# One 512-column pass per high weight tile in the two first MLP projections, and a VectorE addition of the two PSUM halves

## The chip, the cores and the metric

The kernel runs on one core of a Trainium2 chip. The metric is device time in microseconds: the median of three runs, 1468.08 us (1465.21 to 1468.5). Five engines share the work: TensorE (PE; its weight loads are listed apart as PEld), VectorE (DVE), ScalarE (ACT), GpSimd (POOL) and SyncE (SP), which issues the weight loads from HBM. Engines run on their own and meet at semaphores.

## The reference, cut to what matters

The program is a conv/SSM block followed by a two-layer block (gated delta rule, then gated linear attention), on 256 tokens of width 1024. Each of the two layers ends in an MLP with a squared ReLU, and the change is in its first product:

```python
def _sq_relu_mlp(h, w1, w2):
    a = jax.nn.relu(jnp.matmul(h, w1))      # (256 x 1024) @ (1024 x 4096)
    return jnp.matmul(a * a, w2)            # (256 x 4096) @ (4096 x 1024)
```

## The kernel before

Activations lie transposed: 128 channels on the partitions, the 256 tokens along the free axis. Every fp32 product is made of three products of rounded numbers: a value is split into a high part (`hi`, rounded to fp32r) and a low part (`lo`, the rest), and hi*hi + hi*lo + lo*hi are added up in PSUM.

**Tiling.** A section is one projection. `mlp1_0` and `mlp1_1` are the two first MLP projections, `mlp2_0` and `mlp2_1` the second ones that follow each of them. A section has blocks of 256 output columns; `mlp1` has 16. A block has two tiles `h` = 0, 1 of 128 columns, so `mlp1` has 32 tiles, which I write (block, h). A tile takes 8 slices of 128 input channels.

**TensorE**, in `pe_block`, does for each tile 8 times the pair `whi` x `HH` (line 629) and `whi` x `HL` (line 630), each with 256 moving columns and each with a weight load of its own, and then 8 times `wlo` x `HH` (line 633). The tile's sum stands in one of four PSUM banks `acc[:, q]`, of whose 512 columns 256 are used. Blocks 0 and 1 run in `pe_early` and block 2 in `pe_first`, with other code.

**Weights.** SP loads a block into one of four `raw` slots. ACT rounds each tile to `whi` (`split_hi`, line 482), DVE subtracts to get `wlo` (`split_lo`, line 492). There are four `whi` and four `wlo` slots, so a tile's slot comes free when TensorE is done with the tile four before it.

**The order on ACT and DVE** is written out in `split_section`: in step b both engines first split the two tiles of block b+1, and then take the two tiles of block b out of PSUM (`evac`). An engine works its list strictly in order. In `mlp1` the evacuation on ACT is `relu`: ReLU from PSUM to `TMP` (line 1737) and its square, rounded, to `HIDH` (line 1740). The evacuation on DVE is `lo`: the square again, `TMQ` (line 2414), and `HIDL = TMQ - HIDH` (line 2415). `TMP` and `TMQ` have four places each. ACT waits for DVE only through `hid_lo`, which lets it run four tiles ahead.

**POOL** does in this stretch `third` (the `wlo` of block 2), `norm_pool`, and `pool_shift` (line 792), eight additions `X + NR` that DVE's residual sums in `mlp2` need. After `pool_shift` of layer 0 it builds masks (lines 1351 and 1358) for the second mixer.

Of the kernel before, what the change touches and what calls it, by code (L numbers as in the profile page):

```python
# [13 lines left out]

F32 = mybir.dt.float32
F32R = mybir.dt.float32r
I32 = mybir.dt.int32
ALU = mybir.AluOpType
ACT = mybir.ActivationFunctionType
# [25 lines left out]
def ds(a, n):  # L45
    return bass.ds(a, n)
# [30 lines left out]
class Section:  # L77


    def __init__(self, name, src, nb, kts=(KT,), lo="vector"):  # L80
        self.name, self.src, self.nb, self.kts = name, src, nb, list(kts)
        self.lo = lo
        self.flat = False
        self.chunks = len(self.kts)


def program(nc, a, out):
# [46 lines left out]
    for k in ("conv_b", "conv_a", "xbc", "z", "g", "conv_out", "ssm_out", "w_out", "ffn_in", "ffn_down", "a_qkv", "mlp1_0",  # L134
              "mlp2_0", "mlp1_1", "mlp2_1"):
        SEC[k].flat = True
    EARLY = {"ffn": "ffn_in", "final": "a_qkv", "ln1_0": "mlp1_0", "ln2_0": "b_qk", "ln1_1": "mlp1_1"}
    NORM_OF = {s: n for n, s in EARLY.items()}
    MIX_LOAD = {("xbc", 4): 16, ("xbc", 6): 17, ("z", 6): 18, ("z", 7): 19}
# [65 lines left out]
    with ExitStack() as ctx:  # L205
# [3 lines left out]

        def at(name, tile, shape, dt=F32):  # L210
            return nc.alloc_sbuf_tensor_at(name, shape, dt, offset=base + int(tile * TILE))
# [4 lines left out]
        def sem(name):  # L216
            return ctx.enter_context(nc.semaphore(name))
# [3 lines left out]
        wlo = at("wlo", 48, [P, 4, KT, P], F32R)  # L221
        X = at("X", 64, [P, DT, T])
        H = at("H", 72, [P, DT, T])
        HH = at("HH", 80.125, [P, DT, T], F32R)
        HL = at("HL", 88.125, [P, DT, T], F32R)
        maskf = at("maskf", 96.125, [P, 3 * P])
        maskb = at("maskb", 97.625, [P, 3 * P])
        slo = at("slo", 99.125, [P, 2 * P])
# [298 lines left out]
        def tile_done(eng, s, b, h):  # L527

            eng.wait_ge(w_used, 2 * b + s.t0 + h + 5)
# [67 lines left out]
        def pe_block(pe, s, rhs, free=None, ready=None):  # L597

            def body(b, u, last, j, only=(0, 1)):
                k = kt_of(s, u)  # L600
                if s.name in NORM_OF and b < 2:
                    if b:
                        pe_early(pe, NORM_OF[s.name])
                    return
                if ready and b == (2 if s.name in NORM_OF else 0):
                    pe_first(pe, s, rhs, ready, b, u, j)
                    return
                k0 = sum(s.kts[:u % s.chunks])
                first, final = u % s.chunks == 0, (u + 1) % s.chunks == 0
                for h in only:  # L610
                    if s.name in NORM_BEFORE and last and h == 1:
                        pe_parts(pe, NORM_BEFORE[s.name])
                    tt = 2 * b + s.t0 + h
                    pe.wait_ge(hi_ready, tt + 1)
                    if first:
                        if free:
                            free(b, u, h, j)
                        elif s.name == "g":
                            pe.wait_ge(acc_free, 2 * b + s.o0 + h + 3)
                        elif s.chunks == 1:  # L620
                            pe.wait_ge(acc_free, 2 * b + s.o0 + h + 1)
                        elif s.chunks == 2:
                            pe.wait_ge(acc_free, 4 * j + s.o0 + u // 2 * 2 + h + 1)
                        else:
                            pe.wait_ge(acc_free, 2 * j + s.o0 + h + (1 if s.flat else 3))
                    slot, q = (s.t0 + 2 * u + h) % 4, out_slot(s, u, h, j)
                    for i in range(k):
                        hh, hl = rhs(k0 + i)
                        pe.matmul(acc[:, q, 0:T], whi[:, slot, i], hh, start=first and i == 0, stop=False)  # L629
                        pe.matmul(acc[:, q, 0:T], whi[:, slot, i], hl, start=False, stop=False)  # L630
                    pe.wait_ge(raw_used, 2 * (b + s.w0) + h + 1)
                    for i in range(k):
                        m = pe.matmul(acc[:, q, 0:T], wlo[:, slot, i], rhs(k0 + i)[0], start=False,  # L633
                                      stop=final and i == k - 1)
                    m.then_inc(w_used, 1)
            return body

        def hrhs(k):
            return HH[:, k], HL[:, k]
# [148 lines left out]
        def pool_shift(pool, name):  # L788
            pool.wait_ge(n_std, STDS_SHIFT[name])
            pool.wait_ge(full_ok, FULL[name] - 8)  # L790
            for k in range(DT):
                pool.tensor_tensor(X[:, k], X[:, k], NR[:, 0], ALU.add).then_inc(full_ok, 1)
# [327 lines left out]
        def par_col(name, i=0):  # L1120
            return lambda k: pc(name, i + k)
# [66 lines left out]
        mod1_ok, mod3_ok = sem("mod1_ok"), sem("mod3_ok")  # L1188
        ysq, ysum, ystd, yn, yhi, ylo = (sem(k) for k in ("ysq", "ysum", "ystd", "yn", "yhi", "ylo"))
        mg_ok = sem("mg_ok")  # L1190
        hid_lo = sem("hid_lo")
        mask2 = sem("mask2")
        yz_ok, hid_ok = sem("yz_ok"), sem("hid_ok")
        qkv_ok, ba_p, bet_ok, qkn_ok = (sem(k) for k in ("qkv_ok", "ba_p", "bet_ok", "qkn_ok"))
# [74 lines left out]
        def _(pool):  # L1269
# [25 lines left out]
            def third(name):  # L1295

                s = SEC[EARLY[name]]
                pool.wait_ge(raw_used, 2 * (s.w0 + 2))
                for h in range(2):
                    split_lo(pool, s, 2, 2, h)  # L1300
# [32 lines left out]
            for g in range(2):  # L1333
                for lv in range(7):
                    for u in range(2):
                        l = 2 * g + u
                        pool.wait_ge(at_ok, l + 1)
                        if lv >= 2:
                            pool.wait_ge(p_p, 14 * g + 2 * (lv - 2) + u + 1)
                        if lv == 2:  # L1340
                            pool.wait_ge(xy_ok, 12 * g + u + 1)
                        mask = gm[:, lv]
                        mask = bass.AP(tensor=mask.tensor, offset=mask.offset, ap=[mask.ap[0], [0, 4], [1, P]])
                        pool.tensor_tensor(AM[u][:, lv % 2].rearrange("p (s c) -> p s c", s=4), ATT[u][:], mask,  # L1344
                                           ALU.mult).then_inc(am_ok, 1)
            third("ln1_0")
            norm_pool(pool, "ln1_0", par_col("ln1_b"), X)
            pool_shift(pool, "ln1_0")

            def keep(v, cm, base_, pattern):  # L1350
                c.link(pool.affine_select(out=v, in_=v.bitcast(F32), compare_op=ALU.is_ge, fill=0.0, base=base_,
# [28 lines left out]

            third("ln1_1")
            norm_pool(pool, "ln1_1", par_col("ln1_b", 8), X)
            pool_shift(pool, "ln1_1")


        @block.scalar
        def _(act):
# [342 lines left out]
            def mlp(k):  # L1730
                s = SEC[f"mlp1_{k}"]

                def relu(b, u, h, j):
                    q = (2 * u + h) % 4
                    evac_ready(act, s, b, h)
                    act.wait_ge(hid_lo, 2 * b + 32 * k + h + 1)
                    act.activation(TMP[:, q], acc[:, out_slot(s, u, h), 0:T], ACT.Relu, bias=evac_bias(s, b, u, h))\  # L1737
                       .then_inc(acc_free, 1)
                    act.wait_ge(acc_free, 2 * b + s.o0 + h + 5)
                    act.activation(HIDH[:, ds(2 * b + h, 1)], TMP[:, q], ACT.Square).then_inc(evac_a, 1)  # L1740
                def centre(b):
                    if b == 3:
                        act_shift(act, f"ln1_{k}")
                split_section(act, split_hi, s, relu, extra=centre)
                if k == 0:
                    small_hi(2, ws3)
                split_section(act, split_hi, SEC[f"mlp2_{k}"], None, extra=last_act(act) if k else early_act(act, "ln2_0"))
                norm_act(act, f"ln2_{k}", par_col("ln2_b", 8 * k), X if k else None)
# [106 lines left out]
        def _(v):  # L1855
# [551 lines left out]
            def mlp(k):  # L2407
                s = SEC[f"mlp1_{k}"]

                def lo(b, u, h, j):  # L2410
                    q = (2 * u + h) % 4
                    i = 2 * b + h
                    v.wait_ge(evac_a, EV[s.name] + 2 * b + h + 1)
                    c.link(v.tensor_tensor(TMQ[:, q], TMP[:, q], TMP[:, q], ALU.mult))  # L2414
                    v.tensor_tensor(HIDL[:, ds(i, 1)], TMQ[:, q], HIDH[:, ds(i, 1)].bitcast(F32), ALU.subtract)\
                     .then_inc(hid_lo, 1)
                split_section(v, split_lo, s, lo, c, 8)
                s2 = SEC[f"mlp2_{k}"]
                if k == 0:
                    small_lo(2, ws3)  # L2420
                v.wait_ge(full_ok, FULL[f"ln1_{k}"])
                split_section(v, split_lo, s2, residual(s2, None),
                              **(dict(extra=last_dve(v, c)) if k else early_dve(v, c, "ln2_0")))
                norm_dve(v, c, f"ln2_{k}", par_col("ln2_g", 8 * k), par_col("ln2_b", 8 * k))
# [624 lines left out]
```

## Time and profile before

| what | value |
|---|---|
| median of three runs | 1468.08 us |
| the profiled execution: span from first to last instruction | 1462.3 us |
| time around the span (median less span) | 5.8 us |
| PE busy | 1386.1 us, 95% |
| PEld busy | 1349.0 us, 92% |
| DVE busy | 1010.8 us, 69% |
| ACT busy | 775.5 us, 53% |
| POOL busy | 391.7 us, 27% |

The shares are means over many stages. A matmul's own duration in the records (0.28 us) is longer than the distance from one start to the next, because matmuls are pipelined: what counts is the distance between starts. The profile is of a single execution, so sums are made against its span, with the 5.8 us around it left as they are.

### The profile page before, as it was taken

The numbers are of one execution on the slowest core, as the hardware profiler recorded it, in microseconds if no ns is written. First come the engines' busy times: TensorE is split into PE (matmuls) and PEld (weight loads), VectorE is DVE, ScalarE is ACT, GpSimd is POOL, SyncE is SP. The second block draws the span as 40 slices with busy tenths as digits, with TensorE's granted clock in tenths as the row PEclk, the third lists the DMA queues.
The fourth block names the chain that finished last, engine by engine and source line by source line (L and its number), as shares of the span: only waits on it lengthen the run. The fifth ranks groups of instructions, "written<-read, shape, count | busy, mean of one in ns | idle before, by whom it ended". The sixth has DMA issues, their size and how long they took to land.

```text
span 1462.3 us, 27094 instructions
## 1 busy us (share of the span) xinstructions
PE 1386.1 (95%) x10999; PEld 1349.0 (92%) x10999; DVE 1010.8 (69%) x1790; ACT 775.5 (53%) x1221; POOL 391.7 (27%) x344
## 2 busy tenths in 40 slices
PE   4899999999999999999998899999999998999997
PEld 4899998989999999999988789999998997999996
DVE  5878899857587765679475568965466566986444
ACT  3534465577474443656763546654355744766343
POOL 1046784312510000038471401760007000320000
PEclk9899999999999999989999999999999999999998
DMA  9965663224556645745310004555554411465540
GB/s 352 378 210 178 190 213 116 87 94 163 177 202 231 218 150 162 221 116 173 101 44 1 1 30 145 173 179 197 176 170 124 138 58 59 148 199 184 191 144 29
DMA packets 202488, 223.86 MB, mean 153 GB/s; under 512 B 7608, under 2 KB 197723, under 8 KB 200317
## 3 DMA queue, kind: packets, MB, share of 16 engines
q1 hardware_dynamic: 201072, 220.67, 46.3%
q8 instruction: 87, 1.43, 0.4%
q10 hardware_dynamic: 1293, 1.47, 0.3%
q14 instruction: 36, 0.29, 0.1%
HBM read 221.07 MB, written 1.05 MB: 152 GB/s over the span
## 4 chain that ended last, share of the span: by engine, by line
PE 79%; DVE 10%; ACT 6%; issue 2%; POOL 1%; DMA 1%; SPq 0%; ACTq 0%; DVEq 0%; POOLq 0%
PE acc L629 19%; PE acc L630 19%; PE acc L633 19%; DVE pm L2011 2%; PE acc L730 1%; DVE wlo L492 1%; PE acc L576 1%; PE acc L577 1%; DMA XIN<-in_x 1%; ACT whi L482 1%; PE acc L583 1%; DVE ADA2B L1868 1%; PE acc L737 1%; PE acc L2826 1%; PE acc L2822 1%
## 5 line engine op out<-in xcount | busy, mean ns | idle before, releaser
L482 ACT ACTIVATE whi<-raw 128x1024 fp32r<-128x1024 f32 (+2 forms) x380 | 381.0, 1031 | 210.1 <-PE acc L633 197.3
L492 DVE TENSOR_TENSOR wlo<-raw,whi 128x1024 fp32r<-128x1024 f32 (+2 forms) x288 | 337.7, 1202 | 160.0 <-ACT whi L482 157.1
L492 POOL TENSOR_TENSOR wlo<-raw,whi 128x1024 fp32r<-128x1024 f32 x92 | 227.7, 2495 | 758.5 <-ACT whi L482 662.6
L629 PE MATMUL acc<-HH,whi 128*128 128x256 f32 x1664 | 414.9, 287 | 2.2 <-DVE XBC L2025 2.2
L630 PE MATMUL acc<-HL,whi 128*128 128x256 f32 x1664 | 411.2, 285 | 0.0
L629 PEld LDWEIGHTS acc<-HH,whi 128*128 128x128 f32 x1664 | 318.9, 192 | 6.1 <-issue 3.6
L630 PEld LDWEIGHTS acc<-HL,whi 128*128 128x128 f32 x1664 | 319.2, 192 | 0.3 <-issue 0.2
L633 PE MATMUL acc<-HH,wlo 128*128 128x256 f32 x1664 | 233.0, 283 | 0.3 <-POOL wlo L492 0.3
L633 PEld LDWEIGHTS acc<-HH,wlo 128*128 128x128 f32 x1664 | 213.8, 190 | 0.5 <-POOL wlo L492 0.5
L629 PE MATMUL acc<-HIDH,whi 128*128 128x256 f32 x688 | 170.0, 284 | 1.9 <-issue 1.0
L630 PE MATMUL acc<-HIDL,whi 128*128 128x256 f32 x688 | 169.2, 283 | 0.0
L629 PEld LDWEIGHTS acc<-HIDH,whi 128*128 128x128 f32 x688 | 132.0, 192 | 2.5 <-issue 2.4
L630 PEld LDWEIGHTS acc<-HIDL,whi 128*128 128x128 f32 x688 | 132.0, 192 | 0.1
L633 PE MATMUL acc<-HIDH,wlo 128*128 128x256 f32 x688 | 98.2, 283 | 0.0
L633 PEld LDWEIGHTS acc<-HIDH,wlo 128*128 128x128 f32 x688 | 89.5, 192 | 0.0
L2011 DVE SCALAR_TENSOR_TENSOR pm<-UP,par,pm 128x256 f32<-128x256 f32 x156 | 66.3, 479 | 0.0
L1344 POOL TENSOR_TENSOR AM<-ATT,gm 128x512 f32<-128x512 f32 x28 | 38.4, 1395 | 59.1 <-DVE ATT L2335 41.0
L1737 ACT ACTIVATE TMP<-acc 128x256 f32<-128x256 f32 x56 | 21.5, 384 | 58.8 <-PE acc L633 56.3
L2025 DVE SCALAR_TENSOR_TENSOR GB<-acc,par,GB 128x254 f32<-128x254 f32 (+1 forms) x96 | 45.2, 481 | 8.1 <-ACT GB L1595 5.6
L2414 DVE TENSOR_TENSOR TMQ<-TMP 128x256 f32<-128x256 f32 x64 | 29.4, 459 | 29.0 <-ACT HIDH L1740 28.9
L2025 DVE SCALAR_TENSOR_TENSOR XBC<-acc,par,XBC 128x255 f32<-128x255 f32 (+2 forms) x72 | 34.1, 477 | 10.6 <-ACT XBC L1434 10.0
L1700 ACT ACTIVATE M<-XYT 128x512 f32<-128x512 f32 x24 | 15.4, 640 | 39.2 <-DVE XYT L2360 33.8
(573 smaller groups left out, 2498.2 us busy)
## 6 DMA issues: line engine op xcount, KB each, us to landing
raw<-in_mlp_w SPq DMA_DIRECT2D x64, 1024.0 KB, 5.3
raw<-in_w_in SPq DMA_DIRECT2D x36, 1024.0 KB, 5.3
raw<-in_w_ffn_in SPq DMA_DIRECT2D x22, 1024.0 KB, 5.1
raw<-in_a_w_in SPq DMA_DIRECT2D x16, 1024.0 KB, 5.7
raw<-in_b_w_in SPq DMA_DIRECT2D x12, 1024.0 KB, 5.2
ADR<-in_w_ada_ffn SPq DMA_DIRECT2D x8, 1024.0 KB, 10.4
raw<-in_w_ssm_out SPq DMA_DIRECT2D x8, 1024.0 KB, 5.3
raw<-in_w_ffn_down SPq DMA_DIRECT2D x8, 768.0 KB, 4.8
```

The lines of the kernel that those rows point to most:

```text
L482: act.activation(whi[:, (s.t0 + 2 * u + h) % 4, 0:k], raw[:, place(s, b, u) % 4, 0:k, h * P:h * P + P], ACT.Copy).then_inc(hi_ready, 1)
L492: v.tensor_tensor(wlo[:, slot, 0:k], raw[:, place(s, b, u) % 4, 0:k, h * P:h * P + P], whi[:, slot, 0:k].bitcast(F32), ALU.subtract).then_ ...
L576: pe.matmul(acc[:, q, 0:T], whi[:, slot, i], rhs(i)[0], start=i == 0, stop=False)
L629: pe.matmul(acc[:, q, 0:T], whi[:, slot, i], hh, start=first and i == 0, stop=False)
L630: pe.matmul(acc[:, q, 0:T], whi[:, slot, i], hl, start=False, stop=False)
L633: m = pe.matmul(acc[:, q, 0:T], wlo[:, slot, i], rhs(k0 + i)[0], start=False, stop=final and i == k - 1)
L1344: pool.tensor_tensor(AM[u][:, lv % 2].rearrange("p (s c) -> p s c", s=4), ATT[u][:], mask, ALU.mult).then_inc(am_ok, 1)
L1700: act.activation(natural(M2[u], 1 << lv), alternate(XYT[u], 1 << lv), ACT.Copy).then_inc(m2_ok, 1)
L1737: act.activation(TMP[:, q], acc[:, out_slot(s, u, h), 0:T], ACT.Relu, bias=evac_bias(s, b, u, h))\
L2011: c.tick(v.scalar_tensor_tensor(ACC[:, i] if w_ == CW - 1 else sum_, src, wt, sums.get(i, sum_), ALU.mult, ALU.add))
L2025: ins = v.scalar_tensor_tensor(d_, x_, pc(w, i + 24 * tap), d_, ALU.mult, ALU.add)
L2414: c.link(v.tensor_tensor(TMQ[:, q], TMP[:, q], TMP[:, q], ALU.mult))
```

## The change

Sections `mlp1_0` and `mlp1_1` are marked `wide`. For their blocks 3 to 15 (26 tiles in each layer):

- `HH` and `HL` become the two halves of one tensor `HX`, and one matmul of 512 moving columns takes the place of the pair. Columns 0 to 255 of the bank hold hi*hi (and then lo*hi, still 256 columns), columns 256 to 511 hold hi*lo.
- DVE adds the two halves with a `tensor_reduce` from PSUM to `TMP`, and squares the ReLU in one operation, `TMQ = max(TMP, 0) * TMP`.
- ACT only copies (rounds) `TMQ` to `HIDH`, and waits for DVE's square to do so.
- POOL takes over `HIDL = TMQ - HIDH`: six tiles ahead of `pool_shift`, twenty behind it.

```diff
+    for k in ('mlp1_0', 'mlp1_1'):
+        SEC[k].wide = True
...
-        HH = at("HH", 80.125, [P, DT, T], F32R)
-        HL = at("HL", 88.125, [P, DT, T], F32R)
+        HX = at("HX", 80.125, [P, 2, DT, T], F32R)
+        HH, HL = HX[:, 0], HX[:, 1]
...
                         hh, hl = rhs(k0 + i)
+                        if s.wide:
+                            pe.matmul(acc[:, q].rearrange("p (a t) -> p a t", a=2), whi[:, slot, i], pair(s, k0 + i),
+                                      start=first and i == 0, stop=False)
+                            continue
...
+            def hidden_low(k, b0, b1):
+                for i in range(2 * b0, 2 * b1):
+                    pool.wait_ge(evac_a, EV[f"mlp1_{k}"] + i + 1)
+                    pool.tensor_tensor(HIDL[:, i], TMQ[:, i % 4], HIDH[:, i].bitcast(F32), ALU.subtract).then_inc(hid_lo, 1)
             third("ln1_0")
             norm_pool(pool, "ln1_0", par_col("ln1_b"), X)
+            hidden_low(0, 3, 6)
             pool_shift(pool, "ln1_0")
+            hidden_low(0, 6, 16)
...
                 def relu(b, u, h, j):
                     q = (2 * u + h) % 4
+                    if s.wide and b > 2:
+                        act.wait_ge(hid_sq, 26 * k + 2 * b + h - 5)
+                        act.activation(HIDH[:, ds(2 * b + h, 1)], TMQ[:, q], ACT.Copy).then_inc(evac_a, 1)
+                        return
...
+                    if s.wide and b > 2:
+                        tile_done(v, s, b, h)
+                        if b == 3:
+                            v.wait_ge(acc_free, s.o0 + i + 4)
+                        halves = acc[:, out_slot(s, u, h)].rearrange("p (a t) -> p t a", a=2)
+                        v.tensor_reduce(TMP[:, q], halves, X_AXIS, ALU.add).then_inc(acc_free, 1)
+                        v.wait_ge(acc_free, s.o0 + i + 5)
+                        v.wait_ge(hid_lo, 32 * k + i + 1)
+                        v.scalar_tensor_tensor(TMQ[:, q], TMP[:, q], 0.0, TMP[:, q], ALU.max, ALU.mult).then_inc(hid_sq, 1)
+                        return
```

The same two `hidden_low` calls stand around `pool_shift` of layer 1.

On **DVE** in the middle of `mlp1_0`, before: the low parts of a block's two weight tiles, then the two evacuations of the block ahead, which wait for ACT's `HIDH` (`evac_a`); then the next block.

```order
L492 TENSOR_TENSOR wlo<-raw,whi 128x1024 [waits hi_ready,w_used,landed0]
L492 TENSOR_TENSOR wlo<-raw,whi 128x1024 [waits hi_ready,w_used]
L2414 TENSOR_TENSOR TMQ<-TMP 128x256 [waits evac_a]
L2415 TENSOR_TENSOR HIDL<-TMQ,HIDH 128x256 [waits vchain]
L2414 TENSOR_TENSOR TMQ<-TMP 128x256 [waits evac_a]
L2415 TENSOR_TENSOR HIDL<-TMQ,HIDH 128x256 [waits vchain]
```

The same place now; line numbers have moved, and `w_used` is TensorE's word that a tile is done.

```order
L496 TENSOR_TENSOR wlo<-raw,whi 128x1024 [waits hi_ready,w_used,landed0]
L496 TENSOR_TENSOR wlo<-raw,whi 128x1024 [waits hi_ready,w_used]
L2444 TENSOR_REDUCE TMP<-acc 128x256 [waits w_used]
L2447 SCALAR_TENSOR_TENSOR TMQ<-TMP 128x256 [waits hid_lo,acc_free]
L2444 TENSOR_REDUCE TMP<-acc 128x256 [waits w_used]
L2447 SCALAR_TENSOR_TENSOR TMQ<-TMP 128x256 [waits hid_lo,acc_free]
```

The evacuation no longer waits for ACT but for TensorE; the subtraction has left the engine.

On **ACT** at the same place, before: two roundings of weight tiles, then ReLU and square of the two tiles of the block ahead.

```order
L482 ACTIVATE whi<-raw 128x1024 [waits w_used,landed0]
L482 ACTIVATE whi<-raw 128x1024 [waits w_used]
L1737 ACTIVATE TMP<-acc 128x256 [waits hid_lo,w_used]
L1740 ACTIVATE HIDH<-TMP 128x256 [waits acc_free]
L1737 ACTIVATE TMP<-acc 128x256 [waits hid_lo,w_used]
L1740 ACTIVATE HIDH<-TMP 128x256 [waits acc_free]
```

And now, two blocks of it; `hid_sq` counts DVE's squares.

```order
L486 ACTIVATE whi<-raw 128x1024 [waits w_used,landed0]
L486 ACTIVATE whi<-raw 128x1024 [waits w_used]
L1759 ACTIVATE HIDH<-TMQ 128x256 [waits hid_sq] x2
L486 ACTIVATE whi<-raw 128x1024 [waits w_used,landed1]
L486 ACTIVATE whi<-raw 128x1024 [waits w_used]
L1759 ACTIVATE HIDH<-TMQ 128x256 [waits hid_sq] x2
```

Four operations of a block have become two, and these two wait for DVE, with the next block's roundings behind them on ACT.

## Rows read from the trace of the kernel before

**Rows 1.** The page: busy time of the engines; the chain that ended last.

```profile
PE 1386.1 (95%) x10999; PEld 1349.0 (92%) x10999; DVE 1010.8 (69%) x1790; ACT 775.5 (53%) x1221; POOL 391.7 (27%) x344
...
PE 79%; DVE 10%; ACT 6%; issue 2%; POOL 1%; DMA 1%; SPq 0%; ACTq 0%; DVEq 0%; POOLq 0%
```

**Rows 2.** Windows: length, busy PE, PEld, DVE, ACT, POOL, clock, DMA share, GB/s.

```profile
930.00:998.00 68.00, 67.77 (x572) 67.57 (x570) 52.38 (x73) 41.90 (x73) 40.92 (x68) 1.00 0.59 187
...
1140.00:1262.00 122.00, 109.01 (x846) 104.44 (x846) 83.70 (x171) 70.10 (x117) 0.00 (x0) 1.00 0.30 97
1283.00:1351.00 68.00, 68.00 (x576) 68.00 (x575) 52.11 (x75) 42.21 (x73) 8.48 (x8) 1.00 0.59 186
```

**Rows 3.** Timeline, PE, one tile of `mlp1_1`: start, duration, what, count.

```profile
1299.95 0.28 PE L629 MATMUL acc<-HH,whi 128*128 128x256 f32 x1
...
1301.85 1.12 PE L633 MATMUL acc<-HH,wlo 128*128 128x256 f32 x8
1302.80 0.28 PE L629 MATMUL acc<-HH,whi 128*128 128x256 f32 x1
```

**Rows 4.** Timeline, PE, plain fp32 matmuls of 256 columns outside the change.

```profile
723.59 3.62 PE L2757 MATMUL pm<-SQX,maskf 128*128 128x256 f32 x16
```

**Rows 5.** Timeline, ACT and DVE, one block of `mlp1_1`; brackets: idle before, releaser.

```profile
1300.57 0.42 ACT L1740 ACTIVATE HIDH<-TMP 128x256 fp32r<-128x256 f32 x1
...
1300.89 1.99 ACT L482 ACTIVATE whi<-raw 128x1024 fp32r<-128x1024 f32 x2
...
1301.01 0.43 DVE L2414 TENSOR_TENSOR TMQ<-TMP 128x256 f32<-128x256 f32 x1 [1.42 <-ACT HIDH L1740]
...
1302.06 2.36 DVE L492 TENSOR_TENSOR wlo<-raw,whi 128x1024 fp32r<-128x1024 f32 x2 [0.17 <-ACT whi L482]
...
1304.34 0.42 DVE L2414 TENSOR_TENSOR TMQ<-TMP 128x256 f32<-128x256 f32 x1
```

**Rows 6.** Groups by line and shape, whole span: count, busy us, mean ns, idle.

```profile
L2011 DVE SCALAR_TENSOR_TENSOR pm<-UP,par,pm 128x256 f32<-128x256 f32 x156 | 66.3, 479 | 0.0
...
L2493 DVE COPY SS<-pm 128x256 f32<-128x256 f32 x4 | 1.7, 420 | 0.0
...
L1892 DVE COPY par<-pm 128x512 f32<-128x512 f32 x1 | 0.7, 682 | 0.0
...
L1351 POOL TENSOR_SCALAR_AFFINE_SELECT W<-W 128x64 fp32r<-128x64 f32 x64 | 34.5, 539 | 4.4
```

**Rows 7.** Timeline, a hand-over from DVE to a waiting ACT.

```profile
906.37 0.41 DVE L1070 SCALAR_TENSOR_TENSOR NR<-pm,NR 128x256 f32<-128x256 f32 x1
...
906.82 0.51 ACT L1019 ACTIVATE NR<-NR,sc 128x256 f32<-128x256 f32 x1 [2.15 <-DVE NR L1070]
```

**Rows 8.** POOL's additions alone (groups, 1123 to 1127), then DVE beside them (timeline).

```profile
L792 POOL TENSOR_TENSOR X<-X,NR 128x256 f32<-128x256 f32 x6 | 4.2, 725 | 0.5 <-POOL W L1377 0.5
...
930.65 8.49 POOL L792 TENSOR_TENSOR X<-X,NR 128x256 f32<-128x256 f32 x8 [6.07 <-ACT NR L784]
...
931.64 3.38 DVE L492 TENSOR_TENSOR wlo<-raw,whi 128x1024 fp32r<-128x1024 f32 x2
934.95 0.96 DVE L2414 TENSOR_TENSOR TMQ<-TMP 128x256 f32<-128x256 f32 x1
...
938.47 2.94 DVE L492 TENSOR_TENSOR wlo<-raw,whi 128x1024 fp32r<-128x1024 f32 x2
```

**Rows 9.** Timeline, layer 0: tile (3,1), DVE and ACT behind it, and block 1 of `mlp2_0`.

```profile
928.31 1.11 PE L633 MATMUL acc<-HH,wlo 128*128 128x256 f32 x8
...
929.42 0.42 DVE L2414 TENSOR_TENSOR TMQ<-TMP 128x256 f32<-128x256 f32 x1
...
930.20 0.37 ACT L784 ACTIVATE NR<-pm 128x256 f32<-128x256 f32 x1
930.46 2.00 ACT L482 ACTIVATE whi<-raw 128x1024 fp32r<-128x1024 f32 x2
...
1007.25 1.06 ACT L482 ACTIVATE whi<-raw 128x1024 fp32r<-128x1024 f32 x1 [1.88 <-PE acc L633]
...
1008.91 1.12 PE L633 MATMUL acc<-HIDH,wlo 128*128 128x256 f32 x8
```

More of the change, by code:

```diff
@@ L15 @@
 F32 = mybir.dt.float32
+X_AXIS = mybir.AxisListType.X
 F32R = mybir.dt.float32r
@@ L83, in __init__ @@
         self.flat = False
+        self.wide = False
         self.chunks = len(self.kts)
@@ L636, in pe_block, with pair @@
             return body
+        def pair(s, k):
+            return HX[:, :, k]
         def hrhs(k):
@@ L1190, in program @@
         mg_ok = sem("mg_ok")
-        hid_lo = sem("hid_lo")
+        hid_lo, hid_sq = sem("hid_lo"), sem("hid_sq")
         mask2 = sem("mask2")
@@ L1382, in _ @@
             norm_pool(pool, "ln1_1", par_col("ln1_b", 8), X)
+            hidden_low(1, 3, 6)
             pool_shift(pool, "ln1_1")
+            hidden_low(1, 6, 16)
         @block.scalar
```

## The prediction

> **What bounds the kernel now.** I read the page first: PE is busy 95% of the span and carries 79% of the chain that ended last [rows 1]. Then the windows of the two stretches that the change touches: PE is busy 67.77 us of 68 in the first layer and 68.00 of 68 in the second, at the full clock, while DVE is busy some 52 us and ACT some 42 [rows 2]. So TensorE sets the time there, and no engine keeps it waiting. Then the timeline of one tile: from one tile's first matmul to the next one's it is 2.85 us for 24 matmuls, 118.7 ns each [rows 3]; a block of two tiles takes 5.70 us. Last, ACT and DVE in that timeline. DVE waits 1.42 us for ACT once a block, and the order of both is loose: ACT's ReLU waits for TensorE and only for a `hid_lo` of four tiles ago [rows 5].
>
> **TensorE: what goes.** Of the 24 matmuls of a wide tile, 16 become 8 of 512 columns. The trace has none of these. The nearest row is plain fp32 of 256 columns: 16 of them take 3.62 us with the last one's 0.38, that is (3.62-0.38)/15 = 216 ns from start to start, one weight load each [rows 4]. The upper bound is two of the old ones, 237 ns (no gain). I take 216: a pair saves 21 ns, 8 pairs x 52 tiles = 416, so 8.9 us, and a tile would take 2.68 us, a block 5.36. That would be the gain if TensorE stayed the bound.
>
> **The new loop.** The order listing shows what else moves. ACT's copy of tile (b,1) now waits for DVE's square of that tile. Behind that copy in ACT's list stand the two roundings of block b+2; DVE's two `wlo` of block b+2 wait for these; and behind them in DVE's list stand the two evacuations of block b+1, whose last square releases ACT's next copy. So once a block a ring is closed, and TensorE has no part in it. Its length L, from the end of one block's last square to the next one's:
>
> - DVE's end to ACT's start: 906.37+0.41 to 906.82, 0.04 us [rows 7].
> - ACT's copy, to the start of the next rounding: 1300.57 to 1300.89, 0.32 [rows 5]; the square of that row stands for the copy, same size and places.
> - Start of the rounding to start of `wlo`: 1300.89 to 1302.06, 1.17; the two `wlo` up to the next operation: 1302.06 to 1304.34, 2.28 [rows 5].
> - First evacuation of the next block. The trace has no `tensor_reduce`. It reads 512 elements from PSUM and writes 256. The nearest row is the copy of 512 elements from PSUM, 0.68; if the output set the price it would be 0.42; if the strided read cost twice as much per element, 0.42 + 3 x 0.26 = 1.20 [rows 6]. I take 0.68, since every element must be read. Then 0.03 to 0.04 for the wait on its own result (1301.01+0.43 to the next operation), and the square at 66.3/156 = 0.43 from start to start [rows 6]. Sum 1.15.
> - Second evacuation, to the square's end: 0.68 + 0.04 + 0.48 = 1.20.
>
> Together 6.16 us, already over the 5.36 that TensorE would need and over the 5.70 it needs now. DVE has gained work (2.30 us a block for 1.7), but what counts is that the ring is in series.
>
> **POOL beside DVE.** POOL's subtraction reads two SBUF operands, as its additions at line 792 do: 0.725 us alone. Beside such additions DVE's square of `TMP` takes 0.96 instead of 0.42, and a pair of `wlo` 3.38 or 2.94 instead of 2.36 [rows 5, 8]. POOL starts on tile (b,0) when ACT's copy of it is done, about 0.5 us behind DVE's square of it, and DVE's second square is ready about 0.18 us later, with 0.55 of POOL's 0.72 still to go. Bounds: 0 and 0.54 (0.96-0.42); I take 0.54 x 0.55/0.72 = 0.41, as most of the overlap is there. The subtraction of (b,1) falls into DVE's wait for ACT and costs nothing. So L = 6.57. The page SBUF — State Buffer of the Trainium skill, section on the two separate sides, says that the port pair of DVE and GpSimd is a lock held for the whole instruction, the later one blocking. By that rule the square would wait all of 0.55, L would be 6.71 and the total 1493; the rows show both engines slowed beside each other, and can't tell the two apart.
>
> **Sum for one layer.** P is the end of tile (3,1), 928.31+1.11 = 929.42 [rows 9].
> - DVE comes out of its two `wlo` at 929.42 and finds both tiles of block 3 done; two evacuations, 1.15+1.20+0.41 = 2.76.
> - ACT's one `NR` operation stands in the first turn: 930.20 to 930.46, 0.26 [rows 9].
> - 12 turns, from block 3 to block 15: 12 x 6.57 = 78.8.
> - `pool_shift`, now behind block 5: a pair of `wlo` +1.02, a square +0.54, and the subtractions held up behind it beside the next pair, +0.58 [rows 8]; 2.2 in all, between 0 and 3.
> - From the last square to the end of block 1 of `mlp2`, whose weights are rounded behind the last copy: 0.04+0.32+1.06 for ACT [rows 9], then two tiles, 5.70, and 0.2 of start and end: 7.3.
>
> That is P+91.4. Before, that block ends at 1008.91+1.12 = 1010.03, P+80.6 [rows 9]. So 10.8 us are lost in a layer; from there on ACT does not wait for DVE in `mlp2` and TensorE is the bound again, so nothing is given back. The second layer has the same code and the same windows [rows 2]. Two layers: 21.5. Span 1462.3 + 21.5 = 1483.8; with the 5.8 us around it **1490**.
>
> **What costs nothing.** ACT loses two ReLUs and two squares a block, but it then waits. POOL's masks (34.5 us of selections, [rows 6]) come after `mlp1_0` instead of within it, and have the 16 blocks of `mlp2_0` as cover; without that the next section's third block would wait for them. DVE's wait for `hid_lo` is four tiles back, two turns, 13 us, against 8.49 us of `pool_shift` [rows 8]. SP's list is unchanged, and its loads are asked for four blocks ahead. Breaking even needs L = (80.6-7.3-2.2-0.26-2.76)/12 = 5.67.
>
> **Rivals.**
> 1. TensorE stays the bound: faster. It needs a ring of about 5.4 to 5.6 us. With a `tensor_reduce` at 0.42 and POOL out of the way, L = 6.16-0.52 = 5.64 and a layer loses 1.83+0.26+67.7+7.3-80.6 = -3.5: 1461; with no ring at all 1459. For it speaks that 0.42 is a real row, against it that POOL's beside-cost is one too. The page TensorE: Matmul & The Clock Gate, section Back-to-back issue gap, gives N/2.4 + 2.5 ns, by which a pair would save 2.6 ns, 1.1 us in all, and this rival would be no change at 1467; the 118.7 ns of [rows 3] stand against its 109. Chance 0.10.
> 2. Nothing measurable, 1465 to 1471: a short reduce with POOL's share partly paid, or a full one (L = 6.16 gives 1474 without POOL) with some overlap I have not seen. Chance 0.08.
> 3. The strided read costs double: 1.20 instead of 0.68, L = 7.61, 24 us in a layer, 1517. No row for it. Chance 0.08.
> 4. TensorE, now idle 1.2 us in each turn, falls to 1.2 GHz: a block would take 10.7, some 130 us more. In the stretch 1140 to 1262 PE is busy 109.01 of 122 us and the clock reads 1.00 [rows 2]. Chance 0.02.
>
> That the change does not do what it says (no fewer matmuls) the order listing excludes.
>
> **How the numbers follow.** The forecast has 0.72, and its own range goes from 1474 (POOL costs nothing) to about 1503 (a reduce of 0.9). The range that leaves out no more than 0.2 takes in rival 2 and leaves out 1, 3 and 4: 1465 to 1506. A measurement of this kernel can tell about 0.2% from no change. Faster: rival 1, 0.10. Same: 0.08. Slower: 0.72+0.08+0.02 = 0.82.
>
> **What would show it.** In the profile after: PE idle of about 1.2 us once a block in both `mlp1` stretches, ended by ACT's `whi` or DVE's `wlo`; ACT idle before its copy, ended by DVE's square; about 6.6 us from one block to the next; `tensor_reduce` at 0.68; the second square of a block near 0.9 and the first near 0.48. It is wrong if blocks come every 5.4 us with PE busy throughout, or if the reduce reads 0.42 or 1.2.

## The result, and the profile after

The changed kernel takes 1496.68 us (median; 1491.81 to 1500.65, 4 runs), the kernel before beside it 1466.64 us (1461.27 to 1468.5, 4 runs): ratio 1.0207, 95% interval 1.0189 to 1.0225. It is slower by 30 us, where 1490 was forecast, some 23 more than before. The profiled execution has a span of 1494.9 us against 1462.3.

The page of the changed kernel, busy time and the chain, answers to [rows 1]:

```profile
PE 1398.0 (94%) x10583; PEld 1338.3 (90%) x10583; DVE 1031.5 (69%) x1790; ACT 755.6 (51%) x1169; POOL 425.8 (28%) x396
...
PE 64%; DVE 20%; ACT 7%; issue 5%; DMA 2%; POOL 1%; SPq 0%; DVEq 0%; ACTq 0%; POOLq 0%
```

TensorE does 416 matmuls fewer, but its share of the chain fell from 79% to 64%, and DVE's rose from 10% to 20%: the ring has joined the path. The windows of the changed kernel (columns as in [rows 2]): the ring in the first layer, the end of `mlp1_0`, the first tile of `mlp2_0`, the ring in the second layer:

```profile
961.00:1008.00 47.00, 43.31 (x239) 36.72 (x237) 35.19 (x43) 19.70 (x30) 10.97 (x16) 1.00 0.53 168
1008.00:1013.10 5.10, 0.29 (x4) 0.12 (x2) 4.10 (x6) 2.16 (x3) 0.88 (x2) 0.91 0.34 107
1013.10:1018.50 5.40, 5.40 (x25) 5.40 (x26) 3.94 (x4) 2.62 (x4) 4.38 (x6) 0.50 0.49 172
...
1330.00:1377.00 47.00, 43.27 (x237) 36.65 (x237) 35.61 (x44) 19.52 (x30) 11.03 (x15) 1.00 0.53 167
```

PE was busy nearly throughout in [rows 2]; now it is idle 3.7 of 47 us while the ring turns. The next two lines were not in the forecast: for 5.1 us between the two projections TensorE hardly works, and then it runs the next 5.4 us at a granted clock of 0.50, that is 1.2 of 2.4 GHz.

One turn of the ring, from the timeline of the changed kernel (start, duration, what; in brackets the idle time ahead and its releaser):

```profile
963.45 2.36 DVE L496 TENSOR_TENSOR wlo<-raw,whi 128x1024 fp32r<-128x1024 f32 x2 [1.53 <-ACT whi L486]
...
965.73 0.68 DVE L2444 TENSOR_REDUCE TMP<-acc 128x256 f32<-128x512 f32 x1
...
966.29 2.03 PE L634 MATMUL acc<-HX,whi 128*128 128x512 f32 x8
966.45 0.42 DVE L2447 SCALAR_TENSOR_TENSOR TMQ<-TMP 128x256 f32<-128x256 f32 x1
966.79 0.68 DVE L2444 TENSOR_REDUCE TMP<-acc 128x256 f32<-128x512 f32 x1
966.90 0.42 ACT L1759 ACTIVATE HIDH<-TMQ 128x256 fp32r<-128x256 f32 x1 [2.64 <-DVE TMQ L2447]
967.40 0.74 POOL L1362 TENSOR_TENSOR HIDL<-TMQ,HIDH 128x256 fp32r<-128x256 f32 x1 [4.21 <-ACT HIDH L1759]
967.51 0.91 DVE L2447 SCALAR_TENSOR_TENSOR TMQ<-TMP 128x256 f32<-128x256 f32 x1
...
968.45 0.42 ACT L1759 ACTIVATE HIDH<-TMQ 128x256 fp32r<-128x256 f32 x1 [1.13 <-DVE TMQ L2447]
968.77 1.99 ACT L486 ACTIVATE whi<-raw 128x1024 fp32r<-128x1024 f32 x2
...
969.87 2.12 PE L634 MATMUL acc<-HX,whi 128*128 128x512 f32 x8 [0.60 <-ACT whi L486]
969.95 2.36 DVE L496 TENSOR_TENSOR wlo<-raw,whi 128x1024 fp32r<-128x1024 f32 x2 [1.53 <-ACT whi L486]
```

Read it as a circle: DVE's two `wlo` (963.45), reduce and square of the first tile, reduce and square of the second, ACT's copy (968.45), two roundings (968.77), and DVE's next `wlo` at 969.95, 6.50 us after the last. ACT, DVE and TensorE all wait somewhere in each turn; DVE waits 1.53 us for ACT, and ACT waits 2.64 us for DVE's first square and 1.13 us for its second.

The end of `mlp1_0` in the changed kernel, timeline. Tile (15,1) ends at 1008.24:

```profile
1007.14 1.10 PE L641 MATMUL acc<-HX,wlo 128*128 128x256 f32 x8
...
1012.27 0.68 DVE L2444 TENSOR_REDUCE TMP<-acc 128x256 f32<-128x512 f32 x1
...
1012.99 0.90 DVE L2447 SCALAR_TENSOR_TENSOR TMQ<-TMP 128x256 f32<-128x256 f32 x1
...
1013.05 0.55 PE L637 MATMUL acc<-HIDH,whi 128*128 128x256 f32 x1 [4.81 <-DVE TMP L2444]
...
1016.60 1.91 PE L641 MATMUL acc<-HIDH,wlo 128*128 128x256 f32 x8
```

`mlp2_0` starts only at 1013.05, 4.81 us after TensorE was done, and the row names what it waited for: DVE's last `tensor_reduce`. Its first tile then needs 5.46 us (to 1018.51). At the same place in the kernel before, timeline:

```profile
998.29 0.36 PE L629 MATMUL acc<-HIDH,whi 128*128 128x256 f32 x1 [0.52 <-issue]
...
1000.27 1.12 PE L633 MATMUL acc<-HIDH,wlo 128*128 128x256 f32 x8
```

There the wait was 0.52 us and the first tile took 3.10 (998.29 to 1001.39).

### The profile page after: what moved, and what is told of

It is laid out like the page before. It is cut to its first block, busy times and chain, and to the rows that moved or that the text cites. A ratio compares the mean times of both kernels' runs of the same rounds, so it can differ in the third digit from the quotient of the medians.

```text
span 1494.9 us, 26266 instructions
## 1 busy us (share of the span) xinstructions
PE 1398.0 (94%) x10583; PEld 1338.3 (90%) x10583; DVE 1031.5 (69%) x1790; ACT 755.6 (51%) x1169; POOL 425.8 (28%) x396
## 4 chain that ended last, share of the span: by engine, by line
PE 64%; DVE 20%; ACT 7%; issue 5%; DMA 2%; POOL 1%; SPq 0%; DVEq 0%; ACTq 0%; POOLq 0%
PE acc L637 15%; PE acc L641 15%; PE acc L638 15%; DVE wlo L496 6%; ACT whi L486 3%; DVE pm L2037 2%; DVE TMP L2444 2%; DVE TMQ L2447 2%; DMA ADR<-in_w_ada_mix 1%; DVE ADA2B L1894 1%; PE acc L580 1%; DMA raw<-in_w_in 1%; PE acc L581 1%; PE acc L2862 1%; PE pm L3004 1%
## 5 line engine op out<-in xcount | busy, mean ns | idle before, releaser
L637 PE MATMUL acc<-HX,whi 128*128 128x256 f32 x1248 | 313.7, 289 | 2.2 <-DVE XBC L2051 2.2
L638 PE MATMUL acc<-HX,whi 128*128 128x256 f32 x1248 | 309.9, 286 | 0.0
L637 PEld LDWEIGHTS acc<-HX,whi 128*128 128x128 f32 x1248 | 240.0, 192 | 6.1 <-issue 3.6
L638 PEld LDWEIGHTS acc<-HX,whi 128*128 128x128 f32 x1248 | 241.0, 193 | 0.3 <-issue 0.2
L641 PE MATMUL acc<-HX,wlo 128*128 128x256 f32 x1664 | 234.7, 284 | 0.4 <-POOL wlo L496 0.4
L641 PEld LDWEIGHTS acc<-HX,wlo 128*128 128x128 f32 x1664 | 219.2, 191 | 5.5 <-POOL wlo L496 0.6
L637 PE MATMUL acc<-HIDH,whi 128*128 128x256 f32 x688 | 173.1, 288 | 10.5 <-DVE TMP L2444 9.6
L634 PE MATMUL acc<-HX,whi 128*128 128x512 f32 x416 | 109.0, 404 | 12.6 <-ACT whi L486 12.6
L634 PEld LDWEIGHTS acc<-HX,whi 128*128 128x128 f32 x416 | 75.6, 191 | 30.1 <-ACT whi L486 15.8
L1759 ACT ACTIVATE HIDH<-TMQ 128x256 fp32r<-128x256 f32 x52 | 21.7, 418 | 109.0 <-DVE TMQ L2447 109.0
L1362 POOL TENSOR_TENSOR HIDL<-TMQ,HIDH 128x256 fp32r<-128x256 f32 x52 | 40.1, 772 | 122.7 <-ACT HIDH L1759 122.7
```

What stands on the lines that cost most here:

```text
L634: pe.matmul(acc[:, q].rearrange("p (a t) -> p a t", a=2), whi[:, slot, i], pair(s, k0 + i), start=first and i == 0, stop=False)
L1362: pool.tensor_tensor(HIDL[:, i], TMQ[:, i % 4], HIDH[:, i].bitcast(F32), ALU.subtract).then_inc(hid_lo, 1)
```

## The experiments

### TensorE's part taken back

Lines 634 and 635, the rest as changed:

```diff
-  pe.matmul(acc[:, q].rearrange("p (a t) -> p a t", a=2), whi[:, slot, i], pair(s, k0 + i), ...)
+  pe.matmul(acc[:, q, 0:T], whi[:, slot, i], hh, start=first and i == 0, stop=False)
+  pe.matmul(acc[:, q, T:2 * T], whi[:, slot, i], hl, start=False, stop=False)
```

> The changed kernel, with TensorE's part undone: in the wide blocks 16 matmuls of 256 columns again (whi x HH into the lower, whi x HL into the upper half of the bank), all else as changed. Theory (the ring ACT copy, two roundings, two wlo, two evacuations, 6.50 us a block, sets the pace): no difference from the changed kernel, 1495 to 1499 us. Rival (the 512-column matmuls, or DVE reading a bank's two halves beside them, cost the time): most of the loss goes, 1466 to 1480.

Measured: 1498.57 us (1496.38 to 1500.46), ratio 1.0225 (1.0210 to 1.0240). The table of TensorE's waits (total us, times, longest) in this kernel:

```profile
PE acc L634 <- ACT whi L486: 10.8, 16, 1.9
...
PE acc L637 <- DVE TMP L2444: 9.5, 2, 4.7
```

The same table of the changed kernel:

```profile
PE acc L634 <- ACT whi L486: 12.6, 16, 2.0
...
PE acc L637 <- DVE TMP L2444: 9.6, 2, 4.8
```

With the old matmuls the loss is the same, and so are the places of the waits. What the matmuls do does not matter while the ring sets the time; the loss lies in the rest of the change, the new evacuation and its order.

### The ring opened

In each step ACT rounds the weights of block b+1 and then copies the hidden tiles of block b-1, not of block b, so that each copy stands one block later in its list:

```diff
+  if s.wide and split is split_hi and b > 2:
+      for b_ in ([b - 1] if b > 3 else []) + ([b] if last else []):
+          for h in range(2):
+              evac(b_, b_ % 4, h, b_ // 4)
-  if evac and (u + 1) % s.chunks == 0:
+  elif evac and (u + 1) % s.chunks == 0:
```

> The changed kernel, with one thing of its order: in the wide blocks ACT copies the hidden tiles of block b-1, not b, behind the rounding of block b+1, so that no rounding stands behind a copy that waits for DVE's square of the block TensorE has just done. Same operations, same number. Theory (the ring): it is open, DVE has 4.6 us of work a block plus up to 1 beside POOL, TensorE is the bound again with blocks of 5.62 us: 1464 to 1470, no PE idle in the middle of the sections. Rival (the work itself, DVE's 683 ns reduces and POOL's subtractions beside it, is too much): blocks stay near 6.5 us, above 1488.

Measured: 1467.77 us (1462.62 to 1470.59, 12 runs), ratio 1.0009 (0.9996 to 1.0021). The windows of this kernel, one in each layer's ring and one over the head of `mlp2_1`:

```profile
929.00:997.00 68.00, 68.00 (x389) 59.37 (x388) 67.13 (x76) 33.94 (x48) 31.21 (x31) 1.00 0.59 190
1290.00:1350.00 60.00, 60.00 (x343) 52.37 (x342) 59.31 (x64) 30.47 (x43) 29.73 (x30) 1.00 0.59 189
1350.00:1368.00 18.00, 16.16 (x110) 15.40 (x110) 12.25 (x14) 6.90 (x10) 3.41 (x4) 0.91 0.54 179
```

TensorE is busy without a gap again, so the place of ACT's two copies a block is what closed the ring, and 29 of the 30 us go with it. The wait at the head of `mlp2` has shrunk with the ring, so the 29 us hold its part too. DVE does the same work as in the changed kernel, and is now busy 67.13 of 68 us: DVE's added work alone did not make the loss, but it leaves nothing to spare. At the head of `mlp2` TensorE still waits, 1.86 us in the first layer and 1.84 in the second, where part of the first tile then ran at half the clock as well; that is about what the wide matmuls save.

### The wait at the head of `mlp2` dropped

`pe_section` waits at its head until every bank of the section before has been read. The two `mlp2` sections join the list that has no such wait; each bank still has its own:

```diff
-  if s.name not in NORM_OF and s.name not in ("xbc", "ssm_out", "w_out", "b_r"):
+  if s.name not in NORM_OF and s.name not in ("xbc", "ssm_out", "w_out", "b_r", "mlp2_0", "mlp2_1"):
       pe.wait_ge(acc_free, s.o0 + 4)
```

> The changed kernel without the wait at the head of mlp2 for all PSUM banks of mlp1 to be read (acc_free, section's start + 4); the wait of each tile for its own bank stays. Theory (that wait took 4.8 us of PE in each layer, and the TensorE clock fell to 0.50 in it, 2.6 us more): TensorE does block 0 of mlp2 inside the ring's last turn, about 6 us less in each layer, 1483 to 1487. Rival (the head of mlp2 is bound by the hidden low parts from POOL or by the rounded weights): 1494 or more.

Measured: 1487.26 us (1486.14 to 1488.52), ratio 1.0148 (1.0134 to 1.0163), 9.4 us less than the changed kernel; the gain is slightly below the expected range. The timeline of this kernel, first tile (3,1) of `mlp1_0` and then the head of `mlp2_0` to the end of its block 1, and a window:

```profile
931.95 1.11 PE L641 MATMUL acc<-HX,wlo 128*128 128x256 f32 x8
...
1009.49 1.10 PE L641 MATMUL acc<-HX,wlo 128*128 128x256 f32 x8
1011.25 0.35 PE L637 MATMUL acc<-HIDH,whi 128*128 128x256 f32 x1 [0.66 <-POOL HIDL L1362]
...
1022.91 1.12 PE L641 MATMUL acc<-HIDH,wlo 128*128 128x256 f32 x8
```

```profile
1005.00:1020.00 15.00, 13.57 (x96) 12.47 (x95) 12.25 (x15) 7.47 (x12) 5.21 (x8) 1.00 0.43 142
```

The wait of 4.81 us is gone, the clock stays at 1.00, and 0.66 us for POOL's `HIDL` has come in its place. So this one wait, which cost 0.52 us before, carried about a third of the loss, the fall of the clock behind it included.

### The wide matmuls alone

The 512 columns stay, the evacuation is the old one and reads only the lower 256 columns; POOL's two `hidden_low` calls are out, as DVE subtracts again.

> TensorE's part alone: 512-column matmuls as changed, but the evacuation of the kernel before (ACT ReLU and square, DVE square and subtraction) which reads only the lower 256 columns; the product high x low of these 26 tiles a layer is thus left out of the result. Theory from the profile after (232 ns from start to start against 2 x 118.7): 5 ns x 416 = 2.2 us less than before, 1463 to 1466. The prediction's price (216 ns): 8.9 us less, 1456 to 1459. Third: no gain at all, 1466 to 1468.

Measured: 1464.14 us (1461.28 to 1465.28, 12 runs), ratio 0.9987 (0.9978 to 0.9996): 1.9 us less than the kernel before. PE is busy 68.00 of 68 us from 929 to 997. With nothing in its way the change to TensorE brings 2 us, not 8.9.

### POOL's subtraction taken away

A fill of `HIDL` with zero stands in its place; it takes 0.31 us and reads nothing:

```diff
-  pool.tensor_tensor(HIDL[:, i], TMQ[:, i % 4], HIDH[:, i].bitcast(F32), ALU.subtract).then_inc(hid_lo, 1)
+  pool.memset(HIDL[:, i].bitcast(F32), 0.0).then_inc(hid_lo, 1)
```

> The changed kernel, with POOL writing zeros to HIDL in place of its subtraction (the low part of the hidden activations of these tiles is left out), at the same places and with the same semaphores. Theory (POOL's two SBUF reads hold up DVE's second square of each block, 0.91 us instead of 0.42): a turn of 6.0 us instead of 6.50, 12 turns and a little of pool_shift in two layers, 12 to 15 us less than the changed kernel, 1481 to 1486; second square at 0.42. Rival (the 0.91 is from something else, as ACT writing beside it): no change, 1495 to 1499.

Measured: 1483.22 us (1480.63 to 1486.93), ratio 1.0114 (1.0095 to 1.0132), 13.5 us less than the changed kernel. DVE and POOL in the timeline of this kernel, one turn:

```profile
965.98 0.68 DVE L2444 TENSOR_REDUCE TMP<-acc 128x256 f32<-128x512 f32 x1
...
967.63 0.32 POOL L1362 MEMSET HIDL<- 128x256 f32 x1 [4.64 <-ACT HIDH L1759]
967.76 0.42 DVE L2447 SCALAR_TENSOR_TENSOR TMQ<-TMP 128x256 f32<-128x256 f32 x1
...
971.99 0.68 DVE L2444 TENSOR_REDUCE TMP<-acc 128x256 f32<-128x512 f32 x1
```

The second square takes 0.42 instead of 0.91, and the turn, from one first reduce (965.98) to the next (971.99), 6.01 instead of 6.50 us. POOL's share is 0.49 us a turn, 24 turns, 11.8 us, and with `pool_shift`'s turn about what was measured. The fill is shorter than the subtraction and reads nothing, and the run changes both; but for 0.19 us (967.76 to 967.95) it lay beside the square and did not lengthen it. Without POOL's subtraction the kernel still loses 16 us to the one before.

### TensorE kept busy through the wait

To see what the half clock costs apart from the wait, 20 plain matmuls into an unused bank were put ahead of `mlp2`, and then 10:

```diff
+  keep_busy(pe, 20)        # the second kernel: 10
   pe.wait_ge(hid_lo, 32 * k + 24 + 4)
   pe_section(pe, SEC[f"mlp2_{k}"], hidrhs, after=last_hidden)
```

> The changed kernel with 20 idle-time matmuls (plain fp32, 256 columns, 216 ns each, into a PSUM bank that nobody reads there) between mlp1 and mlp2 of each layer, where PE waits 4.8 us. Theory (the first tile of mlp2 took 5.4 us instead of 2.88 because the granted clock had fallen to 0.50 in the wait): the clock stays at 1.00, some 2.7 us less in each layer, 1490 to 1493, although work is added. Rival (the tile was slow because of its operands, or of POOL beside it): no change or slower, 1496 to 1500.

Measured: 1500.85 us (1496.32 to 1502.32), ratio 1.0235 (1.0219 to 1.0251), no gain. The timeline of this kernel says why:

```profile
1005.24 8.80 PE L700 MATMUL pm<-maskf 128*128 128x256 f32 x40
1013.69 0.47 PE L637 MATMUL acc<-HIDH,whi 128*128 128x256 f32 x1
```

The 20 calls were 40 matmuls and took 8.80 us, longer than the wait of 4.81 that they were to fill. The clock did stay at 1.00, but `mlp2` started 8.29 us behind tile (15,1) instead of 4.81, 3.5 us late; the time alone could not tell the two apart. Hence the half of it:

> The changed kernel with 10 plain matmuls into an unused bank between mlp1 and mlp2, where it had 20 in the run before this one; there the 20 took 8.80 us, longer than the 4.81 us that TensorE waits, so the first mlp2 tile came late though the clock stayed at 1.00 and its tile lasted 2.88 us. Ten take about 4.4 us and end inside the wait. Theory: TensorE does not fall to half its clock, the first mlp2 tile lasts 2.9 instead of 5.46 us, and ends about 7.8 us behind mlp1's last tile instead of 10.27; 2.5 us a layer, 5 us in all: 1491 to 1492 against 1496.7. Rival: the clock falls all the same, or the time falls by under 1 us, and the 2.6 us of the first mlp2 tile then have another cause than TensorE's standing still.

Measured: 1490.58 us (1488.08 to 1492.89), ratio 1.0165 (1.0152 to 1.0179), 6.1 us less than the changed kernel. The timeline of this kernel, first tile (3,1) of `mlp1_0` and then the filler to the end of block 1 of `mlp2_0`, and a window:

```profile
928.67 1.11 PE L641 MATMUL acc<-HX,wlo 128*128 128x256 f32 x8
...
1007.19 4.48 PE L700 MATMUL pm<-maskf 128*128 128x256 f32 x20
1012.15 0.36 PE L637 MATMUL acc<-HIDH,whi 128*128 128x256 f32 x1 [0.48 <-issue]
...
1022.76 1.12 PE L641 MATMUL acc<-HIDH,wlo 128*128 128x256 f32 x8
```

```profile
1007.00:1015.00 8.00, 7.52 (x47) 6.68 (x47) 5.83 (x8) 4.23 (x7) 2.88 (x5) 1.00 0.56 189
```

TensorE still waits for the same reduce, but works meanwhile; the clock reads 1.00 and the first `mlp2` tile ends 7.89 us behind tile (15,1) instead of 10.27. That is 2.4 us a layer from the clock, 4.7 in all, at work that computes nothing; the last 1.4 of the 6.1 us are not placed.

### Both edits, and their control

The ring opened and the head wait dropped, in the changed kernel:

> The reordered copies and the dropped wait at the head of mlp2 together. Theory: ring open, PE never waits at the head of mlp2 for DVE's last reduce (about 1 us a layer): 1462 to 1468, the same as the kernel before within 0.2%, or a little less. Rival (something else of the change keeps a cost): 1470 or more.

Measured: 1459.66 us (1458.72 to 1460.91, 5 runs), ratio 0.9952 (0.9939 to 0.9964): faster than both kernels, and below the range that was expected. Its windows in the two rings and over the head of `mlp2_0`:

```profile
929.00:997.00 68.00, 68.00 (x391) 59.42 (x390) 67.17 (x74) 33.18 (x47) 33.15 (x32) 1.00 0.58 186
1279.00:1347.00 68.00, 68.00 (x391) 59.41 (x391) 67.17 (x74) 33.17 (x47) 32.40 (x32) 1.00 0.58 186
997.00:1005.00 8.00, 8.00 (x69) 8.00 (x68) 6.85 (x9) 4.94 (x7) 5.58 (x7) 1.00 0.44 138
```

And the kernel before with the head wait dropped and nothing else:

> The kernel before, with the one wait at the head of the two mlp2 sections dropped (the wait for every bank of mlp1 to be read). It tells how much of the gain of the version with both edits belongs to the changed kernel and how much to that wait. Theory: in the kernel before the wait held TensorE for 0.52 us and the first mlp2 tile ended 3.62 us behind the last of mlp1; with both edits it ended 2.87 us behind, so the wait is worth 0.75 us in each layer: 1.5 us, some 1465 against 1466.6. The rest of the 7 us that both edits gained (26 wide tiles x 0.037 = 1.0 us a layer, and what lies between the layers) then belongs to the wide matmuls. Rival: the wait alone is worth 5 us or more, because a drop of the clock goes with it; then the time is below 1462 and the wide matmuls bring about 1 us a layer at most.

Measured: 1464.51 us (1459.27 to 1467.23, 11 runs), ratio 0.9988 (0.9977 to 0.9998): the wait was worth 1.8 us in the kernel before. So about 5 of the 7 us that both edits gain come with the change; by the two intervals it is 2 to 9. In the traces, from tile (3,1) to the end of the second `mlp2` tile the kernel before takes 74.86 us (929.42 to 1004.28) and the one with both edits 73.19 (929.29 to 1002.48): 1.67 a layer, 3.3 in both, of which 0.75 a layer is the head wait and 0.9 the wide matmuls. The other 3.7 us are not settled. The profile of before shows a stretch of 3.4 us at clock 0.50 at 1126.8, between the layers, that the other lacks, and 1.9 us of the difference lie between the layers; one profile of each doesn't tell whether this is the rule. Single profiles differ that much where the code is the same: the kernel before ends tile (3,1) at 929.42, and without the head wait, which only comes later, at 932.63.

## Why the prediction was right, and where its size was off

**The mechanism** was the one forecast: ACT's copy, the roundings, the `wlo` and the evacuations in a ring without TensorE. Opening that ring gave back all but 1 us, and taking TensorE's part back changed nothing.

**The ring's length**, 6.57 forecast, is 6.50: 0.03 + 0.32 for the copy (968.42 to 968.77), 1.18 to the `wlo` (969.95), 2.28 for these, 1.06 for the first evacuation (965.73 to 966.79) and 1.63 for the second (966.79 to 968.42). The two DVE lines in the changed kernel, all their operations (min, median, max ns):

```profile
L2444 DVE TENSOR_REDUCE TMP<-acc x52: 675/683/685, 930.8 to 1381.7; 128x256 f32<-128x512 f32 x52
```

```profile
L2447 DVE SCALAR_TENSOR_TENSOR TMQ<-TMP x52: 424/905/944, 931.5 to 1382.4; 128x256 f32<-128x256 f32 x52
```

The reduce costs what the copy of 512 elements does [rows 6]; the elements read set it, neither the output nor the stride. The second square, 0.91, carries POOL's 0.49 where 0.41 was taken. By the rule that the Trainium skill gives on the page SBUF — State Buffer, in the section on the two separate sides, the later of the two engines blocks; the square would then have run behind POOL's operation, from 968.14 to 968.56. It ended at 968.42, so the trace agrees in the main but not in full. POOL, which began first, lost nothing (0.74, and 0.725 alone [rows 8]), while the square was held up by 0.49 of the 0.63 us that POOL still had to go.

**TensorE's wait in a turn** was forecast at 1.2 us, since a wide block was put at 5.36. It takes 2 x 2.81, so 0.88 is left. The row shows 0.60 of it, as it counts from the modelled end of the matmul before.

**`pool_shift`** cost 2.1 in layer 0 (2.2 forecast), and `P` to the last square of block 3 took 2.79 (2.76). In the timeline of the changed kernel these are `P`, the end of tile (3,1), at 930.70, the end of that square at 933.49, and the end of block 1 of `mlp2_0` at 1027.41:

```profile
929.59 1.11 PE L641 MATMUL acc<-HX,wlo 128*128 128x256 f32 x8
...
932.57 0.92 DVE L2447 SCALAR_TENSOR_TENSOR TMQ<-TMP 128x256 f32<-128x256 f32 x1
...
1026.29 1.12 PE L641 MATMUL acc<-HIDH,wlo 128*128 128x256 f32 x8
```

From 933.49 to the last square at 1013.89 are 80.4 = 0.26 + 78.0 + 2.1. The turn of `pool_shift` is the one with the longest wait in the ring, and TensorE's clock fell behind it too (POOL's additions run from 947.96 to 955.87):

```profile
948.28 3.18 DVE L496 TENSOR_TENSOR wlo<-raw,whi 128x1024 fp32r<-128x1024 f32 x2 [1.53 <-ACT whi L486]
...
951.38 0.68 DVE L2444 TENSOR_REDUCE TMP<-acc 128x256 f32<-128x512 f32 x1
952.09 0.94 DVE L2447 SCALAR_TENSOR_TENSOR TMQ<-TMP 128x256 f32<-128x256 f32 x1
...
956.05 2.52 PE L634 MATMUL acc<-HX,whi 128*128 128x512 f32 x8 [1.98 <-ACT whi L486]
```

The fall cost nothing there, since the ring and not TensorE set the pace: from this `wlo` (948.28) to the next two, 956.13 and 963.45, are 7.85 and 7.32 us, and the two longer pairs of `wlo` (3.18 for 2.36, twice) and the one longer square (0.94 for 0.42) are all of what lies over 6.50.

**The term that was off** is the tail, "from the last square to the end of block 1 of `mlp2`": 7.3 forecast, 13.5 measured (1013.89 to 1027.41). It failed in two ways. First, it took block 0 of `mlp2` to be done by the time that block 1's weights are rounded. I had read the waits of the new evacuation, but not the wait at the head of the next section for the bank counter that the new `tensor_reduce` now raises. Before, the counter was raised by ACT's ReLU, right behind TensorE; now by DVE at the end of its list. So all four tiles of the two blocks came after 1013.05. Second, the clock: the first tile and a part of the second ran at 0.50. Together that is 6.2 us a layer. The first layer lost 16.1 us (P+96.7 against P+80.6), the second 15.8, against 10.8 forecast; 31.9 of the 32.6 us between the spans.

The two runs on this term part the one from the other. With a busy TensorE and the clock at 1.00 the first layer's stretch is P+94.1 (929.78 to 1023.88), so 2.6 us are the clock. Without the wait it is P+91.0 (933.06 to 1024.03), another 3.1 us less, and there P+91.4 was forecast: with the wait gone the sum comes out. In the second layer that run has P+90.7, so the two layers give back 11.3 us, and its span is 8.8 us shorter: its profile came to tile (3,1) 2.4 us later (933.06, not 930.70), for which nothing in the edit is a reason.

**The clock (rival 4)** was set aside by a stretch outside the change. In the ring it was right: waits of 0.6 us turn after turn, and 1.00 all the time from 961 to 1008. It was too narrow in looking at the ring alone; behind the longer waits, 1.98 and 4.81, the clock did fall, and at the head of `mlp2` this cost 2.6 us.

**TensorE's price** was wrong, off the path. Plain fp32 matmuls of 256 columns [rows 4] were a poor stand-in for one of 512 rounded columns: these start (2.03 - 0.39)/7 = 0.234 us apart, 0.39 being one matmul's own duration, where 0.216 was taken and a pair takes 0.237. A wide tile takes 2.81 instead of 2.85, 2 us in 52 tiles. The formula that was cited as speaking against the gain (the Trainium skill, TensorE: Matmul & The Clock Gate, Back-to-back issue gap; the page has it for an isolated matmul) gives 109 and 216 ns for the two widths. Both are too short against the 118.7 and 234 measured, but its difference of 2.5 ns a pair is nearer to the 3 to 5 measured than my 21. **Rival 1** put 1459 for no ring at all; with no ring and the old evacuation the wide matmuls gave 1464. Both edits together did reach 1459.66, but with the head wait dropped, and 3.7 us of that are not settled. **Rival 3** falls with the reduce at 0.68, and rival 2 with the ring at 6.50.

## What to carry to other kernels

When an evacuation moves to another engine, follow every counter that it raises to all who wait for it, the wait at the head of the next section first: here one cost 0.5 us behind a prompt engine and 4.8 behind a late one, with half the clock for some 6 us after that. A copy that one engine makes for another belongs behind the work that the other waits for, not ahead of it: putting two copies a block later in ACT's list brought 29 of the 30 us back. And the time saved on an instruction should be taken from a row of the same instruction, or bounded by nothing saved.

## What the runs showed of the hardware

- A matmul of 512 rounded columns against one weight tile starts every 0.23 us, a pair of 256 columns with a weight load each every 0.237: joining them saved 1 to 2%, so the second weight load and the second start together had cost no more than 3 to 5 ns.
- TensorE's clock read 0.50 after each wait of 4.3 to 4.8 us at the head of `mlp2` that nothing filled, and never in the ring after its waits of 0.6. After waits of 1.84 to 2.00 us in or behind `mlp1` it went either way, down in 8 of 12 cases in six kernels: in the changed kernel both times (1.98, 1.97), with the ring opened in the second layer (1.84) and not in the first (1.86). Ten plain calls in the wait kept it at 1.00.
- A POOL operation of two SBUF operands stretched a DVE operation that reads SBUF twice from 0.42 to 0.91. Beside POOL's additions of `pool_shift` DVE's reduce from PSUM stayed at 0.68 (951.38), while the square right behind it took 0.94.
